# All 33 up units after the first six or five of each FFN as seven block products, with rstd in the down outputs and the angle tables in the first down phase

### What is the reference?

```python
def rms_norm(x, g):
    return x * rsqrt(mean(x * x, axis=-1) + EPS) * g

def swiglu(x, w1, w3, w2):
    return (silu(x @ w1) * (x @ w3)) @ w2          # w1, w3: 1024 x 2816; w2: 2816 x 1024

x = x + 0.5 * swiglu(rms_norm(x, ffn1_norm), ffn1_w1, ffn1_w3, ffn1_w2)     # x: 512 tokens x 1024
p = rms_norm(x, mix_norm) @ w_in
x = x + concat(gated_linear_attention(p), dilated_attention(p)) @ w_out    # rotary tables from positions
x = x + 0.5 * swiglu(rms_norm(x, ffn2_norm), ffn2_w1, ffn2_w3, ffn2_w2)
out = rms_norm(x, final_norm)
```

### What does the change do?

The units in `SEVEN` go from 17 to 33: units 6 to 11 and all ten of the second part in FFN 1, units 5 to 11 and all ten of the second part in FFN 2. In the up phases the up half is multiplied by the gate straight from PSUM instead of by rstd; the product of prod and gate and its semaphore go. rstd is multiplied into each down output (`down_scaled`), or, in the last phase by tokens, through half of a per-token rstd, for which four small matmuls and a small root are added. The token sums are spread over other units. GpSimd's tables wait for the first down phase and use other buffers. The transposes and moves of x to tokens come after the up units of FFN 2 instead of between them, and the scaling of the small gate weights comes ahead of the last down output of FFN 1.

```diff
...
-SEVEN = {(0, 0): (5, 6, 8, 9, 11), (0, 12): (0, 1, 3, 4, 6, 7, 9), (2, 0): (5, 6, 8, 9, 11), (2, 12): ()}
-
-TOKEN_SUMS = {1: (0,), 2: (1, 2, 3)}
+SEVEN = {(0, 0): (6, 7, 8, 9, 10, 11), (0, 12): tuple(range(10)), (2, 0): (5, 6, 7, 8, 9, 10, 11),
+         (2, 12): tuple(range(10))}
+
+TOKEN_SUMS = {0: {1: (0,), 2: (1,), 3: (2, 3)}, 2: {0: (0,), 1: (1,), 2: (2, 3)}}
 PAIRS = KC // 2
...
         pos_i = sb("pos_i", [P, S], I32, early)
-        ang = sb("ang", [P, S], F32, early)
-        turn = sb("turn", [P, S], F32, early)
-        part = sb("part", [P, S], F32, early)
         early.close()
...
         rope_s = sb("rope_s", [P, S])
+        ang, turn, part = rope_c, snap_gate[0], snap_gate[1]
         ident = const[:, C_ID:C_ID + P]
...
         silu_done = sem("silu_done")
-        g_mul = sem("g_mul")
+        down_scaled = sem("down_scaled")
+        half_rstd = sem("half_rstd")
         g_round = sem("g_round")
...
         block = ctx.enter_context(nc.Block())
-        first_squares = [sumsq, square, rstd, ffn_mem[1][2], ffn_mem[1][3], rope_s, part, turn]
+        first_squares = [sumsq[:], square[:], rstd[:], ffn_mem[1][2][:], ffn_mem[1][3][:], rope_s[:], *snap_gate]
         def first_cols(k):
...
                             load(u0 + v, 0, down[1][v])
-                            if v == 0:
+                            if v == 2:
                                 sp.dma_start(x[:, 0:4, S:S + 2 * P], final_gain.rearrange("o (a f) -> (o a) f", f=2 * P)
...
             step(nc.gpsimd.tensor_scalar(ang[:], ang[:], const[:, C_FREQ:C_FREQ + 1], None, ALU.mult))
+            pool.wait_ge(tile_out, BANK_CREDIT + 2 * PARTS[0][1])
             for table, quarter in ((rope_s, 0.0), (rope_c, 0.25)):
-                step(nc.gpsimd.tensor_scalar(turn[:], ang[:], 1 / (2 * math.pi), quarter, ALU.mult, ALU.add))
-                step(nc.gpsimd.tensor_scalar(turn[:], turn[:], MAGIC, None, ALU.add))
-                step(nc.gpsimd.tensor_scalar(turn[:], turn[:], -MAGIC, None, ALU.add))
+                step(nc.gpsimd.tensor_scalar(turn, ang[:], 1 / (2 * math.pi), quarter, ALU.mult, ALU.add))
+                step(nc.gpsimd.tensor_scalar(turn, turn, MAGIC, None, ALU.add))
+                step(nc.gpsimd.tensor_scalar(turn, turn, -MAGIC, None, ALU.add))
                 left = ang
                 for c in TWO_PI:
-                    step(nc.gpsimd.tensor_scalar(part[:], turn[:], c, None, ALU.mult))
-                    step(nc.gpsimd.tensor_tensor(table[:], left[:], part[:], ALU.subtract))
+                    step(nc.gpsimd.tensor_scalar(part, turn, c, None, ALU.mult))
+                    step(nc.gpsimd.tensor_tensor(table[:], left[:], part, ALU.subtract))
                     left = table
...
                 nc.scalar.activation(rstd[:], rstd[:], ACT.Sqrt).then_inc(root_done, 1)
+            def root_of_tokens(n):
+                act.wait_ge(sums_out, n + 1)
+                nc.scalar.activation(rstd_tok[:], rstd_tok[:], ACT.Sqrt).then_inc(root_done, 1)
+
             def move_blocks(n):
...
                     if p:
-                        act.wait_ge(sums_ready, done)
+                        act.wait_ge(sums_step, 3 * done)
                     elif layer == 0:
...
                     def round_g(f):
-                        act.wait_ge(g_mul, gb + a + f + 1)
+                        if u0 + f in sevens:
+                            act.wait_ge(up_half, 2 * sevens.index(u0 + f) + 2)
+                        act.wait_ge(tile_out, BANK_CREDIT + t0 + 2 * f + 2)
                         nc.scalar.activation(g_hi[:, f, :], prod[:], ACT.Copy).then_inc(g_round, 1)
...
                             act.wait_ge(gate_scaled, s - 1)
+                        if term == 0 and layer == 0 and a:
+                            act.wait_ge(ang_sin, 2)
                         if term == 1 and s:
...
                     def up_phase():
+                        made = TOKEN_SUMS[layer] if a == 0 else {}
                         for f in range(n + 1):
                             seven = f < n and u0 + f in sevens
-                            pairs = TOKEN_SUMS.get(f - 1, ()) if a == 0 else ()
+                            pairs, coming = made.get(f - 1, ()), made.get(f, ())
                             if u0 == 0 and f == 2:
...
                             elif u0 == 0 and f == 1:
+                                scale_pair(coming[0])
                                 continue
...
                                     silu(f - 1)
-                                if pairs:
-                                    scale_pair(pairs[0])
                                 if not (u0 == 0 and f == 2):
...
                                     round_pair(p)
+                            if coming:
+                                scale_pair(coming[0])
                             if seven:
...
                                     snap(f, 3)
-                            if layer == 2 and a and f >= 5:
-                                for move in range(3 * (f - 5), min(3 * (f - 5) + 3, MOVES)):
-                                    move_blocks(move)
                     def down(i, j):
...
                             root(NORM[layer])
+                            if layer:
+                                root_of_tokens(NORM[layer] + 1)
                         up_phase()
...
             def square_first(m):
-                nc.scalar.activation(first_squares[m][:], x[:, m, 0:S], ACT.Square).then_inc(first_sq, 1)
+                nc.scalar.activation(first_squares[m], x[:, m, 0:S], ACT.Square).then_inc(first_sq, 1)
             for m in range(2):
...
             root(1)
-            act.wait_ge(sums_out, 3)
-            nc.scalar.activation(rstd_tok[:], rstd_tok[:], ACT.Sqrt).then_inc(root_done, 1)
+            root_of_tokens(2)
             U, T = U_MIX - 1, T_MIX
...
             nc.scalar.activation(credit[:], credit[:], ACT.Sqrt)
+            for move in range(MOVES):
+                move_blocks(move)
             for v in range(2, LAST_UNITS):
...
                         continue
-                    def take_eight(f):
+                    def gate_of_eight(f):
                         t, bank = t0 + 2 * f, 4 if u0 + f == 0 else 2 * (f % 2)
...
                         nc.vector.tensor_tensor(gate[:], ps[bank][:], rstd[:], ALU.mult).then_inc(tile_out, 1)
+
+                    def product_of_eight(f):
+                        t, bank = t0 + 2 * f, 4 if u0 + f == 0 else 2 * (f % 2)
                         dve.wait_ge(tile_done, t + 2)
-                        nc.vector.tensor_tensor(prod[:], ps[bank + 1][:], rstd[:], ALU.mult).then_inc(tile_out, 1)
-
-                    def take_seven(f):
+                        dve.wait_ge(silu_done, gb + a + f + 1)
+                        nc.vector.tensor_tensor(prod[:], ps[bank + 1][:], gate[:], ALU.mult).then_inc(tile_out, 1)
+
+                    def gate_of_seven(f):
                         s, t, bank = sevens.index(u0 + f), t0 + 2 * f, 2 * (f % 2)
...
                                                 ALU.add).then_inc(up_half, 1)
+
+                    def product_of_seven(f):
+                        s, t, bank = sevens.index(u0 + f), t0 + 2 * f, 2 * (f % 2)
+                        dve.wait_ge(silu_done, gb + a + f + 1)
                         dve.wait_ge(up_half, 2 * s + 1)
-                        nc.vector.scalar_tensor_tensor(prod[:, HALF:S], prod[:, HALF:S], -1.0, rstd[:, HALF:S],
+                        nc.vector.scalar_tensor_tensor(prod[:, HALF:S], prod[:, HALF:S], -1.0, gate[:, HALF:S],
                                                        ALU.mult, ALU.mult).then_inc(up_half, 1)
                         dve.wait_ge(tile_done, t + 2)
-                        nc.vector.scalar_tensor_tensor(prod[:, 0:HALF], ps[bank + 1][:, 0:HALF], -1.0, rstd[:, 0:HALF],
+                        nc.vector.scalar_tensor_tensor(prod[:, 0:HALF], ps[bank + 1][:, 0:HALF], -1.0, gate[:, 0:HALF],
                                                        ALU.mult, ALU.mult).then_inc(tile_out, 1)
-                        dve.wait_ge(up_half, 2 * s + 2)
-
-                    def gate_prod(f):
-                        dve.wait_ge(silu_done, gb + a + f + 1)
-                        dve.wait_ge(tile_out, BANK_CREDIT + t0 + 2 * f + 2)
-                        nc.vector.tensor_tensor(prod[:], prod[:], gate[:], ALU.mult).then_inc(g_mul, 1)
                     def low_g(f):
...
                     def up_phase():
+                        made = TOKEN_SUMS[layer] if a == 0 else {}
                         for f in range(n + 1):
                             seven = f < n and u0 + f in sevens
-                            pairs = TOKEN_SUMS.get(f - 1, ()) if a == 0 else ()
+                            pairs = made.get(f - 1, ())
                             summed = False
...
                                 if u0 + f - 1 in sevens:
-                                    take_seven(f - 1)
```

(54 more changed lines are left out.)

### What does the profiler show before the change?

How to read it: one execution, slowest core, us unless ns; L and a number is a source line. 1 busy time by engine, 2 the same in 40 slices (tenths; PEclk the granted TensorE clock), 3 DMA queues, 4 the chain that set the end, 5 groups by cost and what they waited for, 6 DMA issues and landing times.

```text
span 967.4 us, 13238 instructions
## 1 busy us (share of the span) xinstructions
PE 942.7 (97%) x5318; PEld 794.2 (82%) x5318; DVE 609.0 (63%) x838; ACT 401.7 (42%) x577; POOL 50.8 (5%) x35
## 2 busy tenths in 40 slices
PE   9969999999999999999999999998999999999997
PEld 6849998889999887788778778888998888888885
DVE  6888875348787555653587758778874234644326
ACT  7445442124544333631356864545443112222313
POOL 0860000000000000000021100000000000000000
PEclk9989999999999999999999999999999999999999
DMA  7212223323222243224211013222223232255412
GB/s 284 87 44 88 87 100 108 98 87 131 88 88 91 94 158 130 88 88 110 88 44 67 25 62 110 88 87 84 91 77 131 98 130 88 92 149 151 109 43 88
DMA packets 37703, 95.57 MB, mean 99 GB/s; under 512 B 22928, under 2 KB 24336, under 8 KB 29456
## 3 DMA queue, kind: packets, MB, share of 16 engines
q1 hardware_dynamic: 16224, 91.89, 27.0%
q10 hardware_dynamic: 21424, 2.91, 1.9%
HBM read 90.07 MB, written 2.10 MB: 95 GB/s over the span
## 4 chain that ended last, share of the span: by engine, by line
PE 86%; DVE 8%; ACT 4%; issue 2%; DVEq 0%; ACTq 0%
PE bank L1556 22%; PE bank L1558 21%; PE bank L1557 21%; PE bank L1605 5%; PE bank L1609 5%; PE bank L1607 5%; DVE w_lo L948 2%; ACT w_hi L552 2%; PE bank L1898 1%; PE bank L1931 1%; PE bank L1914 1%; DVE tok_sums L1050 1%; ACT x L628 1%; DVE x L1039 1%; ACT tok_sums L634 1%
## 5 line engine op out<-in xcount | busy, mean ns | idle before, releaser
L1556 PE MATMUL bank<-h_both,w_hi 128*128 128x512 f32 x552 | 219.4, 397 | 3.3 <-DVE w_lo L948 2.4
L1557 PE MATMUL bank<-h_both,w_hi 128*128 128x512 f32 x552 | 215.6, 391 | 0.0
L1558 PE MATMUL bank<-h_both,w_lo 128*128 128x512 f32 x552 | 215.5, 390 | 0.0
L552 ACT ACTIVATE w_hi<-raw 128x2048 fp32r<-128x2048 f32 (+2 forms) x70 | 122.0, 1743 | 217.9 <-PE bank L1558 205.3
L948 DVE TENSOR_TENSOR w_lo<-raw,w_hi 128x2048 fp32r<-128x2048 f32 (+2 forms) x70 | 145.4, 2078 | 82.9 <-ACT w_hi L552 82.3
L1556 PEld LDWEIGHTS bank<-h_both,w_hi 128*128 128x128 f32 x552 | 104.0, 188 | 30.7 <-DVE w_lo L948 5.4
L1558 PEld LDWEIGHTS bank<-h_both,w_lo 128*128 128x128 f32 x552 | 103.9, 188 | 22.1
L1557 PEld LDWEIGHTS bank<-h_both,w_hi 128*128 128x128 f32 x552 | 104.1, 189 | 21.6 <-issue 0.7
L1556 PE MATMUL bank<-g_hi,w_hi 128*128 128x512 f32 x272 | 105.9, 389 | 0.0
L1557 PE MATMUL bank<-g_lo,w_hi 128*128 128x512 f32 x272 | 105.8, 389 | 0.0
L1558 PE MATMUL bank<-g_hi,w_lo 128*128 128x512 f32 x272 | 105.8, 389 | 0.0
(11 more groups left out here) (249 smaller groups left out, 1549.4 us busy)
## 6 DMA issues: line engine op xcount, KB each, us to landing
raw<-in_up SPq DMA_DIRECT2D x43, 1024.0 KB, 4.8
raw<-in_w_proj SPq DMA_DIRECT2D x8, 1024.0 KB, 4.8
raw<-in_down1a SPq DMA_DIRECT2D x8, 768.0 KB, 4.2
raw<-in_down2a SPq DMA_DIRECT2D x8, 768.0 KB, 4.2
raw<-in_down1b SPq DMA_DIRECT2D x8, 640.0 KB, 3.9
raw<-in_down2b SPq DMA_DIRECT2D x5, 1024.0 KB, 5.1
raw<-in_w_v SPq DMA_DIRECT2D x4, 1024.0 KB, 4.8
raw<-in_w_o SPq DMA_DIRECT2D x4, 1024.0 KB, 4.7
```

Source lines behind the costliest of these rows:

```text
L552: nc.scalar.activation(w_hi[slot_of(u)][:, 0:size], raw[u % 2][:, 0:size], ACT.Copy).then_inc(w_round, 1)
L1556: nc.tensor.matmul(out, a_hi, b_hi, start=first, stop=False)
L1557: nc.tensor.matmul(out, a_hi, b_lo, start=False, stop=False)
L1558: return nc.tensor.matmul(out, a_lo, b_hi, start=False, stop=last)
```

### What were the times without the change?

| | before |
|---|---|
| median of 3 runs | 969.84 us (969.01 to 971.83) |
| the profiled execution's own time | 969.14 us |
| its span in the trace | 967.4 us |
| TensorE busy | 942.7 us, 97% |
| VectorE busy | 609.0 us, 63% |
| ScalarE busy | 401.7 us, 42% |
| GpSimd busy | 50.8 us, 5% |

### What did the forecast say?

TensorE was taken to set the time in the up phases, with VectorE just fitting. 969.8 - 14 (units) - 10 (waits, restarts) + 4 (ScalarE waits) + 1 (tail, small matmuls) = 951 us; median about 950, between 942 and 961.

### Faster or slower?

Change in run time: -2.6%.

| | before | after |
|---|---|---|
| median | 969.53 us (969.01 to 971.83) | 945.11 us (944.86 to 945.45) |
| ratio, with its 95% interval | | 0.9744 (0.9727 to 0.9761) |
| span of the profiled execution | 967.4 us | 943.6 us |

The account below looks back on a forecast made before the run.

Parts of the forecast that it names:

- The price of a unit: Up phases, TensorE: a seven-product unit takes 0.87 us less than a plain one; sixteen more remove about 14 us.
- VectorE would just fit into TensorE's pace: Rows of seven-product units: without the product of prod and gate VectorE needs about 9.7 us against TensorE's 10.05 us.
- The way to the other side: Units in a row wait for VectorE and ScalarE in turn, 11.6 us each: about 996 us; no chance given.
- The allowance of 4 us for waits on ScalarE: Rows of seven-product units: 0.15 us added for each of 27 units, 4 us in all.
- The 1 us for down outputs and small matmuls: Longer tail of the down outputs and the new small matmuls: 1 us added.
- The waits and slow restarts given back: Nearly all in FFN 1's first units: moved tables and later seven-product units give back about 10 us of TensorE's time.
- GpSimd's tables beside VectorE: First units of FFN 1: beside the angle tables a VectorE split of token sums took 2.29 us instead of 1.22 us.
- the later start of the seven-product units: FFN 1: starting them one unit later, together with moving the tables, gives back about 10 us; no separate size.

### Why was the prediction right, and where its sum was wrong?

The forecast was 950 us, between 942 and 961, against 969.8 us before; measured were 945.1 us. The main cause of the 24.4 us: sixteen more units with seven products took 13.9 us off TensorE's work, and another 20.5 us, net, of TensorE's waits and slow restarts went, 15.0 us of them before the first down phase; 10.6 us came back in the last phase, where ScalarE stood issuing transfers. By the two traces, -13.9 - 20.5 + 10.6 = -23.8 us of span. That the median fell near the forecast is in part luck, as the steps show.

- The price of a unit, 0.87 us, and with it 14 us for sixteen units, was right. Ten plain units had taken 108.80 us and as seven-product units took 100.27 us, 0.85 us each. That is TensorE's own work and not a wait: 48 products started 0.227 us apart in a plain unit, 84 smaller ones 0.119 us apart in a seven-product unit.
- That VectorE would just fit into TensorE's pace once the product of prod and gate was gone (9.7 us of 10.05 us) was right, and it was the condition for the rows of units. A row of ten units took 99.94 us, and in its middle VectorE was busy 9.68 us of 10. With rstd multiplied into the up halves again, VectorE took 10.45 us for a unit (the prediction had 10.4 us), TensorE waited for it from the fourth unit of a row on, and the kernel took 953.25 us, 8.1 us more. In the first down phases, where VectorE has room, the moved operation cost nothing: they took 65.36 and 65.40 us with it and 65.36 us without.
- The way to the other side, that each unit in a row waits for VectorE and ScalarE in turn and takes 11.6 us, did not come: a unit took 9.99 us in FFN 1 and 10.03 us in FFN 2.
- The allowance of 4 us for waits on ScalarE in these rows was too much: the row of ten in FFN 1 ran without a gap, with ScalarE busy 58.74 of 99.94 us, and the other rows lost at most 0.4 us each. (It was worked out for 27 units; all 33 stand in rows.) The 1 us for down outputs and small matmuls was about right: the four small matmuls for the per-token rstd made TensorE's way from the channel sums of FFN 2 to the second product behind them 1.98 us instead of 1.09 us, and the step out of the second down phase of FFN 1 grew from 0.2 to 0.5 us.
- The waits and slow restarts given back were put at 10 us and were 20.5 us net, or about 21.7 us if the 1.2 us just named is not taken off. That is the term that was mis-sized. The kernel before lost 15.0 us before its first down phase beyond the one unit's gain, although the profile shows only 8.1 and 2.4 us of long waits there. After each of them TensorE restarted at half clock (granted clock 0.50, 1.2 GHz): a matmul of 512 columns came every 0.43 us instead of every 0.23 us, and one of 256 columns every 0.21 us instead of every 0.12 us. From the starts, that made about 1.5 us after the first wait and 1.4 us after the second, and a list of waits does not hold it. With a wait of 0.5 us for ScalarE and the longer first steps of two plain units, an estimated 0.5 us each from the three in the second part, this makes up nearly all of the 15.0 us. The rest lay in the first part of FFN 2 (3.5 us net: waits of 1.8 and 1.3 us and what came with them, less 0.9 us for the small matmuls), in the longer first steps of plain units behind seven-product ones in the second part of FFN 1 (1.4 us), and in the mixing layer (0.8 us net), where a wait of 1.1 us for the small gate weights went; the row of ten in FFN 2 lost 0.2 us of its gain. These smaller shares are read from the two traces; no run isolates them.
- The prediction gave GpSimd's tables beside VectorE as the reason for VectorE's early lateness, and named the later start of the seven-product units only as a second measure, without a price for either. The tables are one of two causes. With the tables alone put back at the start the kernel took 948.65 us (3.5 us more), with the old seven-product units and the old order of token sums in the first part of FFN 1 alone 950.58 us (5.5 us more, 0.9 us of it the missing unit), and with both 957.54 us (12.4 us more). Each cause was hidden by the slack that the other change left. Of the 15.9 us gained up to the first down phase these two account for 12.9 us. The last 3.0 us were not isolated; with rstd multiplied into the up halves again and nothing else changed, this stretch became 1.4 us longer, so a part of them may lie there. Nor were the units and the order of the token sums run apart.
- The Trainium skill's page SBUF — State Buffer (section "SBUF: two separate sides") says that VectorE and GpSimd share one pair of ports, that an operation of VectorE with two inputs in SBUF takes it against a GpSimd operation that reads SBUF, and that whichever of the two starts first holds it for its whole instruction. By that rule, the trace agrees: beside the tables a subtraction of two SBUF tensors took up to 2.31 us instead of 1.23 us, and an operation that read a PSUM bank stayed at 0.69 us. Not every operation of the first kind was lengthened: splits of a weight unit took 2.28 and 2.47 us there, against 2.29 us alone. The one of 2.28 us began at 58.00 us, before GpSimd's subtraction at 58.91 us, and there it was GpSimd's that took longer, 2.52 us where the shortest took 1.29 us.
- Not in the sum at all: the last phase. Moving x to tokens now starts behind the last up unit instead of between units. The 16 transfers took ScalarE's queue from 882.4 to 896.8 us, and the rounding of the third weight unit stood behind them; TensorE waited 7.1 us and restarted at half clock, with 14 matmuls in 6.1 us that take 3.2 us at full clock. The phase went from 61.77 to 72.35 us. With only the issuing engine changed to SyncE the kernel took 935.25 us and the phase 62.1 us, at the same place of the transposes. The prediction had no term for what ScalarE's queue has to issue there ahead of its rounding.
- The Trainium skill's page DMA: Bandwidth & Descriptors (section "Issuing engines are not separate DMA queues") says that starting transfers from more than one engine saves only the sequencer's time, "usually small relative to the DMA itself". For one transfer the trace agrees: an issue took 0.79 us in the median, against 3.4 us from issue to landing. Sixteen issues in a row, though, were 14.4 us of ScalarE's queue with other work behind them, and there that time was not small: taking them off this queue was worth 9.9 us.

Two errors, some 11 us too little given back and 10.6 us of loss not seen, nearly cancelled, and that was luck. The 4 us allowed for waits that did not come are most of the distance between forecast and result.

### What carries over to other kernels?

Before a matmul phase gets shorter, add up what the engine that feeds it must do in one unit, including what a unit of another kind between two heavy ones has been absorbing; here one operation of 0.69 us decided between 9.99 and 10.45 us a unit, and moving it to a phase with room avoided that. When transfers are regrouped, count the time of their issue on the engine that issues them as work of that engine: 16 small ones were 14.4 us ahead of the next weight rounding. When waits are to be given back, count the slow restart behind each of them too. And when an engine is late for two reasons, undoing each alone prices neither: undo both too.

### What did the runs show of the hardware?

- Issuing one transfer of a 32-partition block took 0.63 to 1.21 us of ScalarE's queue and 0.66 to 1.27 us of SyncE's (14.4 and 14.6 us for 16).
- After TensorE had waited 8.1 us in the first part of FFN 1, and 7.1 us in the last phase, its granted clock was 0.50 to 0.60 in the stretches of 5 us around the restart (0.50 is its level of 1.2 GHz, 0.60 a mixture of that and 2.4 GHz). So the price of a wait is more than its length: the one of 7.1 us had 2.9 us of slow restart behind it, and the last phase became 10.2 us shorter when the wait was taken away.
- GpSimd's element-wise work beside VectorE lengthened some of VectorE's operations on two SBUF tensors, to as much as 1.81 us from 0.68 us and 2.31 us from 1.23 us, but not those that read PSUM (0.69 us); the same work in a down phase left that phase at 65.36 us.
